# Moving the gate stages ahead of a projection chunk in a hybrid conv / RG-LRU layer

**Profile.** One profiled execution on the slowest core, in us unless ns is written; L12 is line 12 of the kernel. 1 busy time (PEld: TensorE's weight loads), 2 busy tenths in 40 slices (PEclk: granted clock), 3 DMA queues, 4 the chain that ended last, 5 costly groups with the idle time before them and its releaser, 6 DMA issues.

```text
span 966.2 us, 12599 instructions
## 1 busy us (share of the span) xinstructions
PE 889.0 (92%) x4502; PEld 551.5 (57%) x4502; DVE 595.5 (62%) x989; ACT 283.3 (29%) x500; POOL 296.5 (31%) x232
## 2 busy tenths in 40 slices
PE   3998999999999999999899999998989989898994
PEld 1688988879899999755343444333333333333341
DVE  2589976596502542236367777765757675757577
ACT  4474373736333332021311212111212121212122
POOL 0046625354455545122213322330313121213100
PEclk9999999999999999999999999999999999999998
DMA  9962545463654347535989999999999999999981
GB/s 344 356 240 93 178 172 178 172 243 124 224 198 170 136 139 273 219 130 217 369 308 409 409 416 413 417 426 393 414 389 414 396 396 398 407 408 406 410 357 68
DMA packets 59849, 285.69 MB, mean 296 GB/s; under 512 B 6655, under 2 KB 11039, under 8 KB 47252
## 3 DMA queue, kind: packets, MB, share of 16 engines
q1 hardware_dynamic: 56196, 278.63, 74.5%
q0 software_dynamic: 2480, 3.11, 1.1%
q10 hardware_dynamic: 1120, 3.24, 0.9%
HBM read 286.80 MB, written 3.19 MB: 300 GB/s over the span
## 4 chain that ended last, share of the span: by engine, by line
PE 60%; DMA 22%; DVE 11%; ACT 3%; issue 3%; POOL 0%; DVEq 0%; ACTq 0%; POOLq 0%
PE bank L1101 11%; DMA ring<-in_w 10%; PE bank L879 8%; PE bank L880 8%; PE bank L881 8%; PE bank L1116 7%; DMA slot<-in_w 7%; PE bank L947 4%; DMA gate_w<-in_w 4%; PE bank L1102 3%; PE bank L1078 2%; PE bank L815 2%; DVE xcy L1697 1%; PE bank L1056 1%; DMA h_rows<-xcy 1%
## 5 line engine op out<-in xcount | busy, mean ns | idle before, releaser
L475 POOL TENSOR_TENSOR subs<-ring,subs 128x1024 fp32r<-128x1024 f32 x69 | 175.8, 2555 | 213.9 <-ACT subs L1249 213.9
L879 PE MATMUL bank<-h_hl,subs 128*128 128x384 f32 x488 | 166.5, 341 | 7.1 <-POOL subs L475 4.1
L880 PE MATMUL bank<-h_hl,subs 128*128 128x384 f32 x488 | 164.2, 337 | 0.0
L881 PE MATMUL bank<-h_hl,subs 128*128 128x384 f32 x488 | 164.2, 336 | 0.0
L2038 DVE TENSOR_TENSOR lru<-bank,cp 128x512 f32<-128x512 f32 x186 | 116.2, 677 | 72.2 <-PE bank L1078 72.2
L1101 PE MATMUL bank<-ring,x_T 128*64 128x512 f32 x256 | 116.1, 596 | 9.6 <-DMA ring<-in_w 4.9
L1102 PE MATMUL bank<-ring,x_T 128*64 128x512 f32 x256 | 118.1, 605 | 0.0
L2047 DVE TENSOR_TENSOR hg<-hg,lru 128x512 f32<-128x512 f32 x186 | 116.6, 679 | 0.0
L1101 PE MATMUL bank<-slot,x_T 128*64 128x512 f32 x192 | 93.1, 630 | 15.5 <-DMA slot<-in_w 10.5
L666 POOL COPY idx<-lists 64x1 uint32 (+1 forms) x31 | 5.5, 179 | 306.3 <-PE bank L1056 306.3
L879 PEld LDWEIGHTS bank<-h_hl,subs 128*128 128x128 f32 x488 | 91.7, 188 | 13.6 <-issue 9.6
(11 more groups left out here) (247 smaller groups left out, 1510.6 us busy)
## 6 DMA issues: line engine op xcount, KB each, us to landing
ring<-in_w SPq DMA_DIRECT2D x46, 2048.0 KB, 29.2
slot<-in_w SPq DMA_DIRECT2D x36, 2048.0 KB, 28.7
ring<-in_w_in SPq DMA_DIRECT2D x14, 2048.0 KB, 8.0
ring<-in_w_ada SPq DMA_DIRECT2D x12, 2048.0 KB, 8.8
gate_w<-in_w SPq DMA_DIRECT2D x12, 2048.0 KB, 30.2
ring<-in_w_rnn_out SPq DMA_DIRECT2D x2, 2048.0 KB, 8.9
ring<-in_w_conv_out SPq DMA_DIRECT2D x2, 2048.0 KB, 8.3
ring<-in_w_o SPq DMA_DIRECT2D x2, 2048.0 KB, 8.6
```

The lines of the kernel that those rows point to most:

```text
L475: eng.tensor_tensor(pair[:, 1], src, pair[:, 0].bitcast(F32), ALU.subtract).then_inc(done, 1)
L879: eng.matmul(ps[:, 0:T], pair[:, 1, k, :], x[:, 0, k, :], start=(k == 0), stop=False)
L880: eng.matmul(ps[:, 0:T], pair[:, 0, k, :], x[:, 1, k, :], start=False, stop=False)
L881: mm = eng.matmul(ps[:, 0:T], pair[:, 0, k, :], x[:, 0, k, :], start=False, stop=(k == KD - 1))
```

**Timings so far.**

| | before |
|---|---|
| median of 3 runs | 967.9 us (967.68 to 970.68) |
| profiled execution: its own time | 967.9 us |
| profiled execution: span | 966.2 us |
| TensorE matmul busy (PE) | 889.0 us, 92% of the span |
| VectorE busy (DVE) | 595.5 us, 62% |
| ScalarE busy (ACT) | 283.3 us, 29% |
| GpSimd busy (POOL) | 296.5 us, 31% |
| mean granted TensorE clock | 0.988 of full speed |
| chain that ended last | PE 60%, DMA 22%, DVE 11%, ACT 3%, issue 3% |

**Reference program.**

```python
def rg_lru(xc, h0, w_a, b_a, w_x, b_x, lam, reverse):
    ...
    r = jax.nn.sigmoid(jnp.einsum('bnhi,hij->bnhj', xh, w_a).reshape(bsz, n, D_RNN) + b_a).astype(F32)
    i = jax.nn.sigmoid(jnp.einsum('bnhi,hij->bnhj', xh, w_x).reshape(bsz, n, D_RNN) + b_x).astype(F32)
    log_a = -RG_C * r * jax.nn.softplus(-lam.astype(F32))
    a = jnp.exp(log_a)
    u = jnp.sqrt(-jnp.expm1(2.0 * log_a)) * (i * xc.astype(F32))
    h = linear_scan(a, u, h0.astype(F32), reverse)
    ...

def token_mixer(h, h0, on_grid, p):
    u = h @ p['w_in']
    b_c, c_c, v_c, x_r, g_r, m_a, m_b = jnp.split(u, IN_SPLITS, axis=-1)
    y_a = (b_c * conv_over_tokens(c_c * v_c, p['conv_w'], CONV_MIX_LEFT, on_grid)) @ p['w_conv_out']
    x_c = conv_over_tokens(x_r, p['rnn_conv_w'], RNN_CONV_LEFT, False) + p['rnn_conv_b']
    h_f, last_f = rg_lru(x_c, ...)
    h_b, last_b = rg_lru(x_c, ...)
    y_b = ((h_f + h_b).astype(h.dtype) * jax.nn.gelu(g_r)) @ p['w_rnn_out']
    merged = jax.nn.sigmoid(m_a) * y_a + jax.nn.sigmoid(m_b) * y_b
    return merged @ p['w_o'], jnp.stack([last_f, last_b], axis=1)
```

**Patch.** Gate stage 1 goes ahead of chunk v0, stage 2 ahead of g0 and stage 3 ahead of v1, on TensorE, ScalarE and VectorE. The convolution `conv_grid(0)` and the product `times_gelu(0)` are behind the `gate_inputs` of their stage on VectorE, `conv_grid(1)` behind `gate_inputs(3)`. No instruction is added or left out, and the order of the weight chunks stays.

```diff
-    W_IN = [("xr", 0), 0, ("xr", 1), ("c", 0), ("v", 0), 1, ("b", 0), ("g", 0), 2, ("c", 1), ("v", 1), 3,
+    W_IN = [("xr", 0), 0, ("xr", 1), ("c", 0), 1, ("v", 0), ("b", 0), 2, ("g", 0), ("c", 1), 3, ("v", 1),
             ("b", 1), ("g", 1), ("ma", 0), ("ma", 1), ("mb", 0), ("mb", 1)]
...
             copy_c(0)
+            gate_sigmoids(1)
+            gate_exps(1)
+            feed_behind("v", 0)
+            gate_roots(1)
             follow("v", 0)
             ada_copy(4)
-            gate_sigmoids(1)
-            gate_exps(1)
-            feed_behind("b", 0)
-            gate_roots(1)
             follow("b", 0)
             ada_copy(5)
-            gelus(0)
             gate_sigmoids(2)
             gate_exps(2)
-            feed_behind("c", CT)
+            feed_behind("g", 0)
             gate_roots(2)
+            gelus(0)
             copy_c(1)
+            gate_sigmoids(3)
+            gate_exps(3)
+            feed_behind("v", 4)
+            gate_roots(3)
             follow("v", 1)
             ada_copy(8)
-            gate_sigmoids(3)
-            gate_exps(3)
-            feed_behind("b", CT)
-            gate_roots(3)
...
             scans(0)
+            gate_inputs(1)
             conv_grid(0)
-            gate_inputs(1)
             scans(1)
             times_b(0)
             ada_columns(4)
+            gate_inputs(2)
             times_gelu(0)
             ada_columns(5)
-            gate_inputs(2)
             scans(2)
             ada_columns(6)
+            gate_inputs(3)
             conv_grid(1)
+            scans(3)
             ada_columns(7)
-            gate_inputs(3)
-            scans(3)
```

**Effect.** New time over old: 1.009, so slower.

| | before | after |
|---|---|---|
| median | 968.32 us (5 runs) | 977.64 us (5 runs, 975.09 to 978.77) |
| ratio | | 1.009, 95% interval 1.0068 to 1.011 |
| profiled execution: its own time | 967.9 us | 975.82 us |
| profiled execution: span | 966.2 us | 974.1 us |
| PE / DVE / ACT / POOL busy | 889.0 / 595.5 / 283.3 / 296.5 us | 891.1 / 595.6 / 283.1 / 292.7 us |

What follows compares the result with a forecast made beforehand. TensorE was taken to bound the stretch between 100 and 265 us, so that only its idle time changes. 967.9 - 7.7 removed + 7.1 added (5.6, 0.4 and 1.1) = 967.3 us, range 964.0 to 971.5 us.

Steps and rivals of the forecast that it cites:

- The first hole: Between gate stage 1 and v0: TensorE idles 5.6 us until stage 0's scans, a table load and one sigmoid free the bank.
- The late weight splits: Behind the early gate stage 1: late high parts of weight quarters v3 and b0 add 0.4 and 1.1 us.
- Later stages should wait for nothing: Stages after the early gate stage 1: TensorE has no new waits there, so nothing is added to the sum.
- What was removed: Gate stages 1 and 3: 2 x 2.4 us plus 2.9 us of TensorE idle time given back, 7.7 us in all.

**Why the prediction was wrong.**

The prediction said 967.3 us, no change to speak of: 7.7 us of idle time on TensorE removed, 7.1 us added by starting gate stage 1 early, and nothing lost later. Measured were 977.64 us against 968.32 us. The main cause: tiles take the eight PSUM banks in turn, and the new order makes TensorE stand still in three holes of 4.6, 3.3 and 3.2 us for banks that are read late, 11.1 us against 6.7 us before in waits of at most 1.4 us. Behind each hole it runs for 3 us or more at a granted clock of 0.50, half of full speed. The touched part of the program became 9.1 us longer (310.1 against 300.9 us).

- **The first hole: right, with a smaller size.** I expected 5.6 us between the end of gate stage 1 and the first tile of projection chunk v0; it was 4.6 us. That the scans of stage 0 would speed up once GpSimd had nothing to split was right: 8.9 us instead of 13.1 us, with scans of 0.94 to 1.00 us that had taken up to 3.10 us. The Trainium skill ("SBUF — State Buffer", section "SBUF: two separate sides") describes a port pair that VectorE and GpSimd share under an exclusive lock held for a whole instruction; on VectorE's side it concerns instructions with two SBUF inputs, against a GpSimd instruction that reads SBUF, and those in a two-port mode. The trace agrees: before the change the scan of 3.10 us ended 0.8 us behind the GpSimd subtraction that had started first. The 1 us of difference is about ScalarE's table load of 1.28 us, which I put behind the scans: it ran at 104.55 us, during the wait.
- **The late weight splits: wrong.** I added 1.5 us for two weight quarters whose high parts ScalarE would write late; none came late. From 100 to 300 us TensorE waited for neither half of any quarter, and its total wait for GpSimd, which writes the low parts, is 4.1 us in both kernels. The half clock behind the hole took their place: about 2.5 us lost, against the 1.0 us by which the hole was shorter and the 1.5 us of splits. So the sum for the stretch up to the second chunk behind the hole (4.7 us expected, 5.0 measured) was right by compensation.
- **"Later stages should wait for nothing": this step failed.** It cost two holes. With stage 1 alone moved the kernel took 971.65 us and neither hole appeared; with stages 2 and 3 moved too it took 977.64 us. I took it that VectorE would have read each bank by the time TensorE came round to it, and gave no row for that. In fact the four channels of the convolution took 19.3 us (127.20 to 146.54) where they had taken 13.1 us, one of their instruction pairs 5.31 us instead of 1.28, with GpSimd busy for 14.5 of the 20 us from 130 to 150. The scans, which now stand behind the convolution, ended at 157.5 us, and the bank of b0, which VectorE reads behind them, came free when TensorE had already waited 3.3 us. The convolution's extra 6.2 us are more than those 3.3 us, so by this estimate the bank would have been free in time without them; no run tested that alone. The stretch with stage 2 became 3.5 us longer; without the move of stage 2 it was 1.7 us shorter than before.
- **The reading of the small modulation tile 7 was overlooked.** The change puts VectorE's read of that tile, 128x4 per instruction, behind the scans of stage 3, which take about 13 us, while TensorE needs the bank two tiles behind the chunk b1, for the first tile of the next chunk. With the read put back ahead of the scans, and nothing else changed, that hole was gone, the next chunk and its modulation tiles took 21.4 us instead of 26.3 us, and the kernel took 974.22 us.
- **The half clock: not in the prediction at all.** I took idle time as lost one to one. With small matmuls whose products nobody reads placed into the holes, the clock stayed at 1.00, the touched part took 306.5 us instead of 310.1 us, and the kernel 974.24 us against 977.64 us, though TensorE did more work. The totals alone would not decide it, since the intervals of the two ratios overlap (1.0031 to 1.0082 and 1.0068 to 1.011). The Trainium skill ("TensorE: Matmul & The Clock Gate", section "What's actually happening") says that the clock is passed either at full or at half rate, and falls to half when TensorE idles; windows of 0.50 and 1.00 with transitions between them agree.
- **What was removed: right.** The waits inside gate stage 3 went, and its stretch became 2.5 us shorter, against 2.4 us expected. But this gain depended on stage 2 being early: with stage 3 moved alone, a wait of 4.0 us for the small modulation tile 6 came instead, and the kernel took 975.69 us.

Arithmetic, against the kernel before: the forecast for the touched part was -0.6 us. The stretch with stage 2, 3.5 measured against -1.4 expected, adds 4.9; the stretch from the large modulation tile 9 on, with hole 3, 3.2 against -1.4, adds 4.6; the other two stretches add 0.2. The sum is 9.1 us, as measured.

What stays open: how the 9.1 us divide exactly between idle time and clock. Idle time listed by the profile rose by 4.4 us, which leaves 4.7 us; filling the holes gave back 3.5 us and cost something itself. Over all runs the mean granted clock was 0.988 before, 0.982 after and 0.986 with the holes filled. At an equal mean clock of 0.984 the changed kernel still took 975.09 us in one run and the kernel before 968.12 and 968.73 us in two. So the mean clock over a run does not settle the division either.

**What to carry to other kernels.**

When tiles take PSUM banks in turn, a reordering has to be checked for every tile: who reads the tile eight places ahead, and what stands in front of that read on its engine, small reads included. An engine that is not the bottleneck needs slack measured at its contended durations, here 5.31 us and not 1.28. And a long wait of TensorE can cost more than its own length: all eight unfilled waits of 3.2 us or more in these profiles were followed by a granted clock of 0.50. Short waits are not safe either, as two pairs of at most 1.4 us had the same effect, but most had none.

**What was not expected of the hardware.**

- Waits of 3.2 to 4.6 us of TensorE were each followed by 3 to 6 us at a granted clock of 0.50. Short waits on equal code had no fixed effect. In gate stage 1, two waits of 0.3 and 1.4 us left the clock at 1.00 in the kernel before, and the same two were followed by 0.71 over 5 us with stage 3 moved alone. In stage 3, two waits of 1.0 us left it at 1.00 before, and the same two were followed by 0.67 over 5 us with stage 1 moved alone.
- The same code in two profiles differed by 1.9 us, by the length of a hole and the clock behind it (49.4 and 51.3 us for the stretch with stage 2). This may account for much of the scatter of 975.09 to 978.77 us between runs of the changed kernel; the fastest of them had the highest mean clock, 0.984.
- ScalarE's table load ran ahead of a semaphore wait where the wait came from VectorE (104.55 us, with the sigmoids at 112.11 us), and behind the wait for TensorE's tile at the same instruction before the change (120.02 us).
